# Splitting the conv mixer's input product into three steps that alternate with output products

### Which function is being tuned?

```python
def conv_mixer(h, hist, w_conv_in, conv_w, w_conv_out):
    L = h.shape[1]
    z = h @ w_conv_in
    b, c, v = jnp.split(z, 3, axis=-1)
    u = c * v
    uf = jnp.concatenate([hist.astype(u.dtype), u], axis=1)
    y = conv_w[0] * uf[:, 0:L]
    for k in range(1, CONV_WIDTH):
        y = y + conv_w[k] * uf[:, k:k + L]
    return (b * y) @ w_conv_out, uf[:, -(CONV_WIDTH - 1):]

def sqrelu_mlp(h, w_up, w_down):
    a = jax.nn.relu(h @ w_up)
    return (a * a) @ w_down

def trunk(x, ...):
    for i in range(DEPTH):
        h = rmsnorm(x, norm_mix[i])
        dx = pool_mixer(h, ...) if i % 2 == 0 else conv_mixer(h, ...)
        x = x + dx
        x = x + sqrelu_mlp(rmsnorm(x, norm_mlp[i]), w_up[i], w_down[i])
    return rmsnorm(x, norm_final)
```

### What does the change do?

The step `cin` becomes three steps, `cv`, `cin` and `cg`, each with one product, one bank and its own part of the gating, so a group has six first-half steps, and the steps of the second half are spread over them (eight `cout` steps as 1, 1, 2, 1, 1, 2). The order by hand of two steps in VectorE's queue goes. After the last weight item of layer 1's first MLP chunk the plan waits 40 steps, not 2, before it places the next chunk's preparation. The halo sum is placed behind the first product of the group after next, not behind the halo product.

```diff
@@ first_half
-    return [("cin", it, jj) for jj in range(2)]
+    return [(kind, it, jj) for jj in range(2) for kind in ("cv", "cin", "cg")]
@@ plan
     staging += staged_items(SUPS[3], None, 2)
+    staging[-1] = (40, staging[-1][1])
...
         if step[0] in ("up", "down", "cin", "cout", "product"):
             background()
-        if step[0] == "down_halo" and ITS[step[1]][0] == LAST_SUP0:
+        if step == ("up", ITS.index((LAST_SUP0, SAMPLE)) + 2, 0):
             seq.append(("halo_sum",))
@@ lanes
-    it = ITS.index((FIRST_CONV, SAMPLE))
-    for jj, m in ((0, T1), (1, T4)):
-        out["dve"].remove(("cin", it, jj))
-        out["dve"].insert(out["dve"].index(("product", it - 1, m)) + 1, ("cin", it, jj))
@@ TensorE
-            elif kind == "cin":
+            elif kind in ("cv", "cin", "cg"):
...
-                for x, sec in enumerate((2, 1, 0)):
-                    n = width(it) if sec else 128 * len(GRP[g])
-                    wait_bank(kb + x)
-                    for d in range(8):
-                        mm = e.matmul(bank(kb + x)[:, 0:n], w_cin_of(ci, sec)[:, d, jj * 128:(jj + 1) * 128],
-                                      hT[:, d, c0:c0 + n], start=d == 0, stop=d == 7)
-                    mm.then_inc(pe_ps, 1)
+                n = width(it) if sec else 128 * len(GRP[g])
+                wait_bank(kb)
+                for d in range(8):
+                    mm = e.matmul(bank(kb)[:, 0:n], w_cin_of(ci, sec)[:, d, jj * 128:(jj + 1) * 128],
+                                  hT[:, d, c0:c0 + n], start=d == 0, stop=d == 7)
+                mm.then_inc(pe_ps, 1)
             elif kind == "cout":
...
-                e.wait_ge(dve_ps, due("dv", ("cin", it, 1), 2))
+                e.wait_ge(dve_ps, due("dv", ("cg", it, 1)))
@@ ScalarE
+            elif kind == "cv":
...
+                e.wait_ge(pe_ps, kp + 1)
+                e.copy(out=v_sb[kc % 2][:, 0:width(it)], in_=bank(kb)[:, 0:width(it)]).then_inc(act_ps, 1)
@@ VectorE
+            elif kind == "cg":
...
                 e.wait_ge(pe_ps, it_after[it - 2])
-                e.wait_ge(pe_ps, kp + 3)
-                e.wait_ge(dve_y, kys + 2)
-                e.tensor_tensor(out=conv_view(g, gT[it % 2][:, jj, 0:n]), in0=conv_view(g, bank(kb + 2)[:, 0:n]),
+                e.wait_ge(pe_ps, kp + 1)
+                e.wait_ge(dve_y, due("ys", ("cin", it, jj), 2))
+                e.tensor_tensor(out=conv_view(g, gT[it % 2][:, jj, 0:n]), in0=conv_view(g, bank(kb)[:, 0:n]),
                                 in1=y, op=ALU.mult).then_inc(dve_ps, 1)
```

More of the change, by code:

```diff
@@ L133, in freed_by @@
     kind = step[0]
-    if kind not in ("up", "product", "cin", "cout", "down_halo") or step[1] != last_it(ITS[step[1]][0]):
+    if kind not in ("up", "product", "cg", "cout", "down_halo") or step[1] != last_it(ITS[step[1]][0]):
         return []
@@ L140, in freed_by @@
         return [(ci, ("d", step[2]))]
-    if kind == "cin" and step[2] == 1:
+    if kind == "cg" and step[2] == 1:
         return [(ci, ("s", x)) for x in range(3)]
@@ L276, in emit @@
     def emit(step):
-        if step[0] in ("up", "cin"):
+        if step[0] in ("up", "cv"):
             ci = ITS[step[1]][0]
@@ L284, in emit @@
                     to_turn.append((0, norm(*to_norm.pop(0))))
-            if step == ("cin", ITS.index((FIRST_CONV, SAMPLE)), 0):
+            if step == ("cv", ITS.index((FIRST_CONV, SAMPLE)), 0):
                 seq.append(("conv_state_in",))
@@ L313, in emit @@
                 free.append((P.slot[b], (b, step)))
-        if step == ("cin", last_it(LAST_CONV), 1):
+        if step == ("cg", last_it(LAST_CONV), 1):
             seq.append(("conv_state_out",))
@@ L358, in advance @@
     def advance(n):
-        while n > 0 and ahead and (ahead[0][0] not in ("up", "cin") or ready(ahead[0])):
+        while n > 0 and ahead and (ahead[0][0] not in ("up", "cv") or ready(ahead[0])):
             emit(ahead.pop())
@@ L461, in fills @@
         return "D"
-    if kind == "cin":
-        return "ADD"
+    if kind == "cv":
+        return "A"
+    if kind in ("cin", "cg"):
+        return "D"
     return ""
@@ L555, in parts @@
         return ["pe", "dve"] if s[2] == 1 else ["sp"]
+    if kind == "cv":
+        return ["pe", "act"]
     if kind == "cin":
         return ["pe", "act", "dve"]
+    if kind == "cg":
+        return ["pe", "dve"]
     if kind in ("small_loads", "gfin_load"):
@@ L811, in build_program @@
             last_turn[s[3]] = s
-        if s[0] in ("up", "cin", "down", "down_halo", "cout", "product"):
+        if s[0] in ("up", "cv", "cin", "cg", "down", "down_halo", "cout", "product"):
             ci = ITS[s[1]][0]
@@ L855, in wait_slot @@
         if old == "conv":
-            e.wait_ge(dve_ps, due("dv", cins[-1], 2))
+            e.wait_ge(dve_ps, due("dv", gate_of(cins[-1])))
             e.wait_ge(act_u, C.total["uu"])
@@ L952, in conv_u, with gate_of @@
         return u[:, 2:514], u[:, 1:513], u[:, 0:512], u[:, 512:514]
+    def gate_of(s):
+        return ("cg",) + s[1:]
     def same_buffer(s):
@@ L1159, in program_pe @@
                 c0 = COL[GRP[g][0]]
-                if jj == 0:
+                sec = {"cv": 2, "cin": 1, "cg": 0}[kind]
+                if kind == "cv" and jj == 0:
                     wait_ht(e, it)
                     e.wait_ge(pool_w, due("w", ("piece", ci, 5)))
-                for x, sec in enumerate((2, 1, 0)):
-                    n = width(it) if sec else 128 * len(GRP[g])
-                    wait_bank(kb + x)
-                    for d in range(8):
-                        mm = e.matmul(bank(kb + x)[:, 0:n], w_cin_of(ci, sec)[:, d, jj * 128:(jj + 1) * 128],
-                                      hT[:, d, c0:c0 + n], start=d == 0, stop=d == 7)
-                    mm.then_inc(pe_ps, 1)
+                n = width(it) if sec else 128 * len(GRP[g])
[4 more added lines that the diff above has]
+                mm.then_inc(pe_ps, 1)
             elif kind == "cout":
@@ L1261, in program_act @@
                 e.activation(out=o, in_=z, func=AF.Square).then_inc(act_ps, 1)
+            elif kind == "cv":
+                it, jj = s[1:]
+                kc = C.before["yy", ("cin", it, jj)]
+                before = same_buffer(("cin", it, jj))
+                if before is None:
+                    e.wait_ge(in_cw, 16)
+                    e.wait_ge(in_sconv, 16)
+                else:
+                    e.wait_ge(dve_ps, due("dv", before))
+                e.wait_ge(pe_ps, kp + 1)
+                e.copy(out=v_sb[kc % 2][:, 0:width(it)], in_=bank(kb)[:, 0:width(it)]).then_inc(act_ps, 1)
             elif kind == "cin":
@@ L1270, in program_act @@
                 before = same_buffer(s)
[L1271 to L1277, removed]
                 if g == SAMPLE:
@@ L1283, in program_act @@
                 if before is not None:
-                    e.wait_ge(dve_ps, due("dv", before, 2))
+                    e.wait_ge(dve_ps, due("dv", gate_of(before)))
                 e.wait_ge(dve_ps, due("dv", s))
@@ L1452, in program_dve @@
                 j = 2 * q + jj
-                kv, kc, kys = C.before["av", s], C.before["yy", s], C.before["ys", s]
+                kc, kys = C.before["yy", s], C.before["ys", s]
                 ucur, us1, us2, ulast = conv_u(g, jj)
                 before = same_buffer(s)
-                e.wait_ge(pe_ps, kp + 2)
-                e.wait_ge(act_ps, kv + 1)
+                e.wait_ge(pe_ps, kp + 1)
+                e.wait_ge(act_ps, due("av", ("cv", it, jj)))
                 if before is not None:
@@ L1461, in program_dve @@
                     e.wait_ge(act_u, due("uu", s))
-                    e.tensor_tensor(out=ubuf[jj][:, 516:518], in0=bank(kb + 1)[:, 256:258],
+                    e.tensor_tensor(out=ubuf[jj][:, 516:518], in0=bank(kb)[:, 256:258],
                                     in1=v_sb[kc % 2][:, 256:258], op=ALU.mult)
-                e.tensor_tensor(out=ucur, in0=conv_view(g, bank(kb + 1)[:, 0:n]),
+                e.tensor_tensor(out=ucur, in0=conv_view(g, bank(kb)[:, 0:n]),
                                 in1=conv_view(g, v_sb[kc % 2][:, 0:n]), op=ALU.mult).then_inc(dve_ps, 1)
@@ L1473, in program_dve @@
                                        op0=ALU.mult, op1=ALU.add).then_inc(dve_y, 1)
+            elif kind == "cg":
+                it, jj = s[1:]
+                g = ITS[it][1]
+                n = 128 * len(GRP[g])
+                y = conv_view(g, ybuf[C.before["yy", ("cin", it, jj)] % 2][:, 0:n])
                 e.wait_ge(pe_ps, it_after[it - 2])
-                e.wait_ge(pe_ps, kp + 3)
-                e.wait_ge(dve_y, kys + 2)
-                e.tensor_tensor(out=conv_view(g, gT[it % 2][:, jj, 0:n]), in0=conv_view(g, bank(kb + 2)[:, 0:n]),
+                e.wait_ge(pe_ps, kp + 1)
+                e.wait_ge(dve_y, due("ys", ("cin", it, jj), 2))
+                e.tensor_tensor(out=conv_view(g, gT[it % 2][:, jj, 0:n]), in0=conv_view(g, bank(kb)[:, 0:n]),
```

### What does the profiler show before the change?

One profiled execution on the slowest core, in us unless ns is written; L12 is line 12 of the kernel. 1 busy time (PEld: TensorE's weight loads), 2 busy tenths in 40 slices (PEclk: granted clock), 3 DMA queues, 4 the chain that ended last, 5 costly groups with the idle time before them and its releaser, 6 DMA issues.

```text
span 1296.5 us, 27574 instructions; the slowest of 8 cores (1289.0 to 1296.5 us)
## 1 busy us (share of the span) xinstructions
PE 1253.2 (97%) x8506; PEld 809.8 (62%) x8648; DVE 771.0 (59%) x1244; ACT 582.1 (45%) x1167; POOL 500.6 (39%) x674
## 2 busy tenths in 40 slices
PE   5999999999999999999999998999999999999997
PEld 3766657666766666644544443666666666666664
DVE  5777534445554444467887777555454545545667
ACT  7785544334333456642222235733333333334665
POOL 4626645433542221245555526461245334510000
PEclk9999999999999999999999999899999999999999
DMA  8752365344342612344343524851434263412122
GB/s 248 242 178 65 130 205 175 109 160 151 119 155 81 194 37 36 72 116 151 131 136 131 178 63 112 209 171 50 144 126 140 82 208 122 157 53 98 68 96 114
DMA packets 101355, 168.95 MB, mean 130 GB/s; under 512 B 43432, under 2 KB 68776, under 8 KB 101216
## 3 DMA queue, kind: packets, MB, share of 16 engines
q1 hardware_dynamic: 101214, 167.18, 41.1%
q10 hardware_dynamic: 2, 0.00, 0.0%
HBM read 122.21 MB, written 35.48 MB: 122 GB/s over the span
## 4 chain that ended last, share of the span: by engine, by line
PE 91%; ACT 2%; DMA 2%; DVE 2%; issue 2%; SPq 0%; DVEq 0%; ACTq 0%; POOL 0%; POOLq 0%
PE ps L1071 34%; PE ps L1093 28%; PE ps L1167 14%; PE ps L1106 4%; PE ps L1178 4%; PE ps L1118 4%; DMA identb<-ident 1%; DMA wpf<-w_pool 1%; PE ps L1043 1%; ACT junk L1196 1%; PE ps L1056 1%; ACT aT L1261 0%; ACT relu L1250 0%; PE ps L1131 0%; DVE X L1421 0%
## 5 line engine op out<-in xcount | busy, mean ns | idle before, releaser
L1421 DVE TENSOR_TENSOR X<-ps,X 128x512 f32<-128x512 f32 x441 | 304.8, 691 | 358.0 <-PE ps L1093 357.4
L1071 PE MATMUL ps<-hT,ring 128*128 128x256 bf16 (+1 forms) x4032 | 485.2, 274 | 0.1
L1071 PEld LDWEIGHTS ps<-hT,ring 128*128 128x128 bf16 x4032 | 395.8, 98 | 101.6 <-issue 1.7
L1093 PE MATMUL ps<-ring,aT 128*128 128x512 bf16 x1662 | 409.3, 380 | 10.4 <-DVE aT L1409 2.7
L1250 ACT ACTIVATE relu<-ps 128x512 f32<-128x512 f32 (+2 forms) x312 | 174.5, 559 | 439.2 <-PE ps L1071 413.2
L1093 PEld LDWEIGHTS ps<-ring,aT 128*128 128x128 bf16 x1764 | 172.1, 98 | 162.8 <-issue 9.2
L1588 POOL TENSOR_SCALAR ring<-stage,gcolsb 128x256 bf16<-128x256 f32 x320 | 159.9, 519 | 251.0 <-DMA stage<-wst 128.1
L1261 ACT ACTIVATE aT<-relu 128x512 bf16<-128x512 f32 (+2 forms) x312 | 184.7, 592 | 33.9 <-PE ps L1118 4.9
L1167 PE MATMUL ps<-hT,ring 128*128 128x512 bf16 (+2 forms) x944 | 192.3, 357 | 1.0
L1447 DVE TENSOR_TENSOR X<-ps,X 128x512 f32<-128x512 f32 x216 | 137.7, 683 | 44.6 <-PE ps L1118 39.8
L1167 PEld LDWEIGHTS ps<-hT,ring 128*128 128x128 bf16 x960 | 93.7, 98 | 95.3 <-issue 1.4
(11 more groups left out here) (91 smaller groups left out, 852.2 us busy)
## 6 DMA issues: line engine op xcount, KB each, us to landing
stage<-wst SPq DMA_DIRECT2D x152, 512.0 KB, 4.9
wmix<-outb SPq DMA_DIRECT2D x28, 896.0 KB, 4.9
ring<-wmix SPq DMA_DIRECT2D x49, 512.0 KB, 4.4
X<-xin SPq DMA_DIRECT2D x18, 512.0 KB, 9.4
y<-yo SPq DMA_DIRECT2D x16, 512.0 KB, 2.6
X<-wst SPq DMA_DIRECT2D x8, 512.0 KB, 8.9
wpf<-w_pool SPq DMA_DIRECT2D x2, 512.0 KB, 9.9
y<-yo SPq DMA_DIRECT2D x4, 256.0 KB, 2.2
```

Source lines behind the costliest of these rows:

```text
L1071: mm = e.matmul(bank(kb)[:, 256 * x:256 * x + n], w_sup_of(ci, fb // 2)[:, d, (fb % 2) * 128:(fb % 2) * 128 + 128], hT[:, d, c0:c0 + n], s ...
L1093: mm = e.matmul(bank(kb), sup_operand(it, m)[:, k, :], w_mix_of(ci, m)[:, k, :], start=opens_bank(s) and k == 0, stop=k == 3, skip_group_c ...
L1421: e.tensor_tensor(out=x, in0=bank(kb), in1=x, op=ALU.add).then_inc(dve_ps, 1)
```

### How fast was the old version?

| | before |
|---|---|
| median of 3 runs | 1299.36 us |
| the profiled execution, its own time | 1297.99 us |
| its span on the slowest core (core 0) | 1296.5 us |
| spans of the 8 cores | 1289.0 to 1296.5 us |
| TensorE busy | 1253.2 us (97%) |
| VectorE busy | 771.0 us (59%) |
| ScalarE busy | 582.1 us (45%) |
| GpSimd busy | 500.6 us (39%) |
| granted TensorE clock, core 0 | 0.993 |

### What was expected?

TensorE sets the time in the conv chunks, so only waits can go or come: some 7 to 9 us returned against 8 to 10 us of new waits sum to about zero, 1299 us, range 1291 to 1307.

### What happened to the run time?

New time over old: 1.0101, so slower.

The changed kernel took 1312.11 us, the median of 4 runs, beside 1299.69 us for the kernel before in the same session: a ratio of 1.0101 (95% interval 1.008 to 1.0121), so it is slower by 0.8 to 1.2%. I had forecast 1299 us in a range of 1291 to 1307 us. Either median takes in one far slower run (1537.13 us, where the cores of one die had a lower clock, and 1427.83 us); without it they are 1310.78 and 1299.36 us, every ratio here leaves such runs out, and the later repeat of the changed kernel is told by its median of 1309.71 us without one (1311.05 us with it).

The account below looks back on a forecast made before the run.

Parts of the forecast that it names:

- the one I named: Conv chunks: the first output product reading gT comes 4.75 or 3.95 us after the C product; gT needs 4.9 to 5.0.
- the sum of the new waits: Conv chunks, at group changes: new waits for gT of about 2.2 us per chunk, 8 to 10 us in four.
- Signalling: Between engines, from the C product's end to the gT reader: about 0.3 us within 4.9 to 5.0 us.
- The waits that I put at 0.25, 0.7 and 1.0 us: New TensorE waits for gT: 0.25 us in general, 1.0 ahead of the 258-column product, 0.7 behind the first prompt group.
- the 16 matmuls at the way out: Where the conv chunks end, behind the 3.22 us wait for gT: 3.58 us instead of 1.75 us.
- what I said would come back: Conv chunks' end and halo transposes: of about 10 us on the profiled core, some 7 to 9 us returned.
- A VectorE with too much work: Rival for the gate-first run, conv chunks: VectorE's work is the same, nothing moves, 1312 us; no chance given.
- The split itself: Rival for the grouped run: three steps with own banks, waits and queue places cost by themselves, above 1306 us; no chance given.
- the delayed preparation crowds later weights: Rival for the side-parts run: delayed preparation crowds the weights of the later chunks, over 1303 us; no chance given.
- The way to a slower kernel that I named: Group ends: VectorE lags over a microsecond, so each of sixteen group changes waits over 1 us: 1308 us; slower 0.32.

### Why was the prediction wrong?

The change splits the conv input product in three and alternates the parts with output products; it also starts a later weight preparation 40 steps later and moves the halo sum. I had forecast no change, 1299 us: 7 to 9 us returned at the halo sum and at the end of the conv chunks, 8 to 10 us of new waits for gT. It took 1312.11 us against 1299.69 us, a ratio of 1.0101 (1.008 to 1.0121).

**The main cause is the one I named, and larger than I made it:** TensorE reaches the first output product that reads a group's gT before the chain over VectorE and ScalarE has written it. That gT is made at the end of the group before. In the old order 8.6 us of other matmuls lay between the C product and that reader; in the new one 4.75 us do, and 3.95 us ahead of a sample group, while the chain takes 5.25 us. The changed kernel waits at sixteen such places, 15.3 us together on the mean of the cores. With no output step behind the first input product of a group and one more behind the last, which puts 6.9 us of work there, and nothing else changed, the kernel took 1294.62 us; with the output products back in two blocks behind whole sets of three input products, 1295.46 us. Both kept the three separate steps. Their ratios to the kernel before are 0.9982 and 0.998, where the change has 1.0101, so 1.2%, about 16 us, is the order of these steps.

**The step that failed is the sum of the new waits.** I put them at 8 to 10 us in four chunks. The sixteen waits before output products are 15.3 us in the trace, and some 17.9 us with the 0.16 us that the modelled end of a matmul hides at each (an estimate, from the place on core 3 where 0.34 us are shown and 0.50 us lost); 3.1 us more stand at the way in. The trace shows four terms where I had one:
- *Signalling.* I allowed about 0.3 us between the engines, 4.9 to 5.0 us in all. The trace has 0.41 us from the end of the C product to u and 0.36 us from gT to the reader; with the 4.48 us from u to gT (I had 4.62) that is 5.25 us in all. The waits that I put at 0.25, 0.7 and 1.0 us cost, with the hidden part, 0.50, 0.93 and 1.37 us on undisturbed cores: about 3.3 us in a full chunk (0.93 + 2 x 0.50 + 1.37), not 2.2. Of the last, 0.05 us is the 258-column product, which I took at 0.93 us and which takes 0.88 us from start to start.
- *Other work in the two queues.* In the last conv chunk the two waits behind the second and third prompt group are 1.35 and 2.30 us where other chunks have 0.34, since ScalarE takes the norms' statistics ahead of v and between v and y: 3.0 us more. Where GpSimd's preparation falls on the gating, single waits grow, as on core 3 at 708.4 us: beside it one y operation of VectorE took 1.57 us, not 0.75 us, and the wait is 1.60 us where the same place in other chunks has 0.77 us.
- *The way in.* I did not price it. With the products of the last MLP group spread among the conv products, VectorE comes late to additions that free a bank. On the core read here that is 1.05, 1.51 and 0.94 us, on the mean of the cores 3.1 us, where the kernel before waits 0.3 us. With the way in alone put back, the waits in the conv stretch were 16.0 us instead of 18.6 us, and the kernel took 1308.2 us against 1309.71 us beside it, with intervals that overlap.
- *The clock.* A wait can be followed by 3.4 us at 1.2 GHz, half of the full 2.4 GHz, which costs 1.7 us. In the conv stretch and just behind it, the profile before has 7 such stretches on the 8 cores and the one after has 12; three each are on core 2, the slowest, and core 6. I took into the sum only those that would go, and a little too much for them: the 16 matmuls at the way out that I put at 3.58 us start within 3.39 us (810.60 to 813.99 us), against 1.75 us at full clock.

**Most of what I said would come back did, but it was not the alternation that brought it.** I had 7 to 9 us returned by interleaving and the moved preparation. The kernel before with only the later preparation and the later halo sum took 1292.28 us against 1298.08 us, 5.8 us less; in the changed kernel the last conv chunk still has waits of 1.35 and 2.30 us. The new order, the way in included, therefore cost more than the result shows: from the ratio of 0.9959 for the side parts to 1.0101 for all is 1.4%, or 18 us. By the profiles the conv stretch is 20.4 us longer than with the side parts alone (286.0 against 265.6 us), with 13.8 us more of waits before output products and 2.8 us more at the way in.

**The rivals.** A VectorE with too much work would be indifferent to the order of its queue. With the gate ahead of one addition and the same work the kernel took 1304.3 us, as expected from 0.6 us off each wait; the ratio to the kernel before is 1.0057, and 1.0101 for the change as it is. The split itself (more steps, semaphores and banks) is ruled out by the 1295.46 us that the kernel took with the three steps and the output products in two blocks; the 3.2 us by which that exceeds the 1292.28 us with the side parts alone are no more than the waits at the way in (3.2 against 0.3 us). That the delayed preparation crowds later weights is ruled out by the 1292.28 us with the side parts alone.

**The way to a slower kernel that I named was not this one.** I put it at 1308 us, by VectorE lagging over a microsecond at each group's end. On core 3 between 582 and 660 us VectorE stood idle 0.35 to 1.17 us before every u but one of a sample group, waiting for the C product. The range ended at 1307 us, 5 us short.

What stays open: the exact share of the way in, and of its two parts, and why some cores drop their clock behind a wait and others do not.

### What carries over to other kernels?

When producer and consumer steps are interleaved more finely, count for every value made by other engines how much TensorE work lies between the matmul that starts its chain and the first matmul that reads it, at the change of groups and at the shortest group too, and compare it with the chain from end to end, handovers included (here 0.77 us of 5.25). Spreading the consumers evenly puts the first of them too early: placing none behind the first producer and one more behind the last kept the alternation and took back about 16 us. When a change has parts that are independent, run them apart; here two small ones worth 5.8 us were hidden behind a large one that cost 18.

### What did the runs show of the hardware?

The clock fell behind the halo sum on five of the eight cores before. There TensorE ran 64 matmuls of two columns in 1.75 us, waited 0.95 us, and ran eight narrow transposes; on core 0 the clock was low for 3.4 us from 455.6 us, just ahead of them, and the product behind them took 2.72 us instead of 1.91 us. Busy time in a stretch on core 0 before (stretch, its length, busy time and instructions of each engine, then the granted clock, DMA share and GB/s):

```profile
455.10:458.50 3.40, 2.76 (x14) 1.79 (x15) 1.75 (x6) 0.00 (x0) 1.78 (x4) 0.58 0.02 5
```

The clock in it is 0.58: the full level for the first 0.5 us, the low one, 0.50, for the rest. With a full product ahead of the transposes and no wait, no core fell there, in the changed kernel or with the side parts alone. At the end of the conv chunks before, seven cores waited 3.2 us; cores 0, 4, 5, 6 and 7 had the low clock behind it, and cores 1 and 3 did not. The page "TensorE: Matmul & The Clock Gate" of the Trainium skill (section "What's actually happening") describes the two levels, a low one for an idle array and a full one for a busy one; the trace agrees, with 1.00 and 0.50 of full speed on either side of each drop read here.

VectorE's y operations, which read both u and yb from SBUF, took 0.75 us alone and up to 1.57 us beside GpSimd's preparation; its additions to X, which read one operand from PSUM, took 0.68 us in either case. The page "SBUF — State Buffer" of the Trainium skill, section "Who interferes with whom", says that a VectorE instruction with two SBUF inputs contends with a GpSimd instruction that reads SBUF, and one with at most one SBUF input does not; the trace agrees, with 1.57 us instead of 0.75 us for a y operation, and 0.68 us for an addition beside GpSimd and without it. That is how a preparation on an engine off the path lengthened a wait of TensorE, and how starting it later shortened one from 3.22 to 1.47 us.
